# Decoder step with attention and recurrence heads: a new order of weight splits, row loads and the last recurrence step in the projection pass

**Profile.** The page is one execution under the profiler, slowest core; times in us unless marked ns, Lnnn a source line. Parts: engine busy times, 40 slices in busy tenths (PEclk is TensorE's granted clock), DMA queues, the critical chain, the costliest instruction groups (busy, mean ns, idle before and its releaser), DMA issues. The chain is left out here.

```text
span 1601.7 us, 29311 instructions
## 1 busy us (share of the span) xinstructions
PE 1504.3 (94%) x11140; PEld 1210.8 (76%) x11140; DVE 953.1 (60%) x2647; ACT 801.6 (50%) x1120; POOL 450.2 (28%) x572
## 2 busy tenths in 40 slices
PE   6999999997899999999999589999999958999998
PEld 5788888876688888888888467767777746777776
DVE  4423212225577777778777479888888856554432
ACT  4434323334656646656656466666666643432320
POOL 2333233323153654654645300000000012311220
PEclk9999999999899999999999769999999968999999
DMA  8533443253501111111010332110000028865652
GB/s 300 215 119 119 158 158 135 104 195 128 201 30 39 61 41 39 56 41 60 34 41 21 121 110 80 35 43 18 14 15 15 21 83 296 267 218 173 222 163 68
DMA packets 82828, 170.44 MB, mean 106 GB/s; under 512 B 9346, under 2 KB 20354, under 8 KB 82690
## 3 DMA queue, kind: packets, MB, share of 16 engines
q1 hardware_dynamic: 82690, 168.58, 30.7%
HBM read 112.45 MB, written 56.10 MB: 105 GB/s over the span
## 5 line engine op out<-in xcount | busy, mean ns | idle before, releaser
L92 PE MATMUL h_banks<-h_w_hi,h_x_hi 128*128 128x512 f32 x1024 | 410.1, 401 | 32.1 <-DMA h_x_lo<-tmp_xl_s 14.8
L94 PE MATMUL h_banks<-h_w_hi,h_x_lo 128*128 128x512 f32 x1024 | 401.1, 392 | 0.0
L93 PE MATMUL h_banks<-h_w_lo,h_x_hi 128*128 128x512 f32 x1024 | 401.1, 392 | 0.0
L92 PEld LDWEIGHTS h_banks<-h_w_hi,h_x_hi 128*128 128x128 f32 x1024 | 194.0, 189 | 72.6 <-DMA h_x_lo<-tmp_xl_s 15.3
L94 PEld LDWEIGHTS h_banks<-h_w_hi,h_x_lo 128*128 128x128 f32 x1024 | 193.5, 189 | 40.9
L93 PEld LDWEIGHTS h_banks<-h_w_lo,h_x_hi 128*128 128x128 f32 x1024 | 194.0, 189 | 37.4
L154 POOL TENSOR_TENSOR h_stage_or_levels<-h_stage_or_levels,h_qk_or_hgrn 128x128 f32<-128x128 f32 x192 | 132.6, 691 | 241.1 <-ACT h_stage_or_levels L660 241.1
L1349 PE MATMUL p_ops<-p_V,p_WT 128*128 128x128 f32 x1088 | 149.7, 284 | 8.7 <-ACT p_WT L1222 8.3
L1213 ACT ACTIVATE p_scores<-p_scores,p_nmx 128x256 f32<-128x256 f32 (+15 forms) x128 | 153.0, 1196 | 6.0 <-DVE p_nmx L1264 5.8
L1349 PEld LDWEIGHTS p_ops<-p_V,p_WT 128*128 128x128 f32 x1088 | 135.1, 196 | 16.7 <-ACT p_WT L1222 15.6
L743 DVE TENSOR_REDUCE h_ss<-h_xs_sq_or_tok 128x8 f32<-128x512 f32 x34 | 21.8, 681 | 200.3 <-ACT h_xs_sq_or_tok L536 200.2
(11 more groups left out here) (227 smaller groups left out, 2702.9 us busy)
## 6 DMA issues: line engine op xcount, KB each, us to landing
h_stage_or_levels<-in_w_in SPq DMA_DIRECT2D x32, 512.0 KB, 6.0
h_xs_sq_or_tok<-in_xT SPq DMA_DIRECT2D x17, 512.0 KB, 6.1
h_qk_or_hgrn<-in_x SPq DMA_DIRECT2D x17, 512.0 KB, 6.0
tmp_xh_s<-h_x_hi SPq DMA_DIRECT2D x17, 512.0 KB, 3.6
h_x_hi<-tmp_xh_s SPq DMA_DIRECT2D x17, 512.0 KB, 3.7
tmp_xl_s<-h_x_lo SPq DMA_DIRECT2D x16, 512.0 KB, 4.8
h_x_lo<-tmp_xl_s SPq DMA_DIRECT2D x16, 512.0 KB, 4.6
f_xt<-in_x SPq DMA_DIRECT2D x16, 512.0 KB, 4.3
```

The costliest lines, as they stand in the source:

```text
L92: eng.matmul(out, x_hi[:, k, :], w_hi[:, k, :], start=(k == 0), stop=False)
L93: eng.matmul(out, x_hi[:, k, :], w_lo[:, k, :], start=False, stop=False)
L94: mm = eng.matmul(out, x_lo[:, k, :], w_hi[:, k, :], start=False, stop=(k == KD - 1))
```

**Starting point.**

| what | value |
|---|---|
| time, median of 3 (lowest to highest) | 1598.51 us (1597.6 to 1600.57) |
| the profiled execution's own time | 1603.46 us |
| its span in the trace | 1601.7 us |
| PE busy / DVE / ACT / POOL | 1504.3 / 953.1 / 801.6 / 450.2 us |
| mean granted clock of TensorE | 0.967 |
| first matmul of the kernel | 10.06 us |
| first matmul of groups 4 to 7 | 405.19 us |
| last matmuls of the projection pass start | 901.42 us |

**Task.**

```python
h = _rms_norm(x, norm_g)
aq, ak, av, ag, hq, hf, hi, hg = split(h @ w_in)         # eight groups of 512 columns
aq, ak = _rope(_rms_norm(aq, q_norm_g), pos), _rope(_rms_norm(ak, k_norm_g), pos)
f = lb + (1.0 - lb) * sigmoid(hf); logf = log(f); hk = 1.0 - f
def step(S, inp):                                        # per chunk
    b = cumsum(lfc, axis=1)
    att = einsum('bthd,bshd,btshd->bhts', qc, kc, exp(b[:, :, None] - b[:, None]))
    o = einsum('bhts,bshv->bthv', att, vc) + einsum('bthd,bhdv->bthv', qc * exp(b), S)
    S_new = exp(b[:, -1])[..., None] * S + einsum('bshd,bshv->bhdv', kc * exp(b[:, -1:] - b), vc)
r = _rms_norm(o_hgrn, hgrn_norm_g) * silu(hg)
```

**Patch.** Weight pieces of group 3 are issued ahead of the stores of x and of the constants, and rounded and subtracted right behind group 2, whose rounding no longer stands behind the squares of tile 1. The rows of x for the norm (`tokens`) are issued one tile earlier. At the end of the first half the jobs of groups 2 and 3 of tile LAST stand ahead of tile 15's, and pieces of group 5 ahead of tile 15's norms; `again(0)` stands ahead of the stores of tile LAST. In the last recurrence step parts of the products of tile LAST move, and the last gated output multiplies gate by norm weights before it waits for the normalized rows.

```diff
  SyncE
             columns(3)
             tokens(1)
+            for n in range(3 * PIECES, 4 * PIECES):
+                piece(n)
             keep_x(0)
             keep_x(1)
...
-            for n in range(3 * PIECES, 4 * PIECES):
-                piece(n)
             tokens(2)
             for t in range(NP - 1):
...
-                    tokens(t + 1)
+                    if t == 2:
+                        tokens(3)
                     if t == NP - 2:
                         for n in range(4 * PIECES, 5 * PIECES):
                             piece(n)
+                    tokens(t + 2)
                     store_qk(t)
...
             keep_x(LAST)
-            tokens(LAST)
             for n in range(5 * PIECES, 6 * PIECES):
                 piece(n)
+            again(0)
             store_qk(LAST)
             store_v(LAST)
-            for n in range(6 * PIECES, 6 * PIECES + 2):
-                piece(n)
-            again(0)
-            for n in range(6 * PIECES + 2, 7 * PIECES):
+            for n in range(6 * PIECES, 7 * PIECES):
                 piece(n)
  GpSimd
+            def gated_at_the_end(t, pt):
+                g3 = gate[:, pt].rearrange("p (h v) -> p h v", h=H)
+                pool.wait_ge(s["gate"], t + 1)
+                pool.tensor_tensor(g3, g3, ng[:, None, :].broadcast_to([P, H, DV]), ALU.mult).then_inc(s["o_g"], 1)
+                pool.wait_ge(s["o_g"], t + 1)
+                pool.wait_ge(s["o_norm"], t + 1)
+                pool.tensor_tensor(o_out, o_out, gate[:, pt], ALU.mult).then_inc(s["o_out"], 1)
...
-            gated(NP - 1, 1)
+            gated_at_the_end(NP - 1, 1)
  ScalarE
             squares_x(0)
             pieces(1)
+            pieces(2)
             squares_x(1)
-            pieces(2)
+            pieces(3)
             root_x(0)
...
             root_qk(1)
-            pieces(3)
             value_out(0)
...
             root_qk(LAST)
+            pieces(5)
             squares_qk(NP - 1)
             root_qk(NP - 1)
-            pieces(5)
  VectorE (the same two moves)
             pieces(2)
+            pieces(3)
             scale_of_x(0)
...
             norm_qk(1)
-            pieces(3)
...
             norm_qk(LAST)
+            pieces(5)
             sums_qk(NP - 1)
             norm_qk(NP - 1)
-            pieces(5)
  TensorE
             job(0, LAST)
-            for g in range(1, 4):
-                job(g, LAST)
-                job(g, NP - 1)
+            job(1, LAST)
+            job(1, NP - 1)
+            job(2, LAST)
+            job(3, LAST)
+            job(2, NP - 1)
+            job(3, NP - 1)
...
                 group(i, p, 1)
+                if i == LAST:
+                    group(i, p, 3, (0, 1))
                 levels(t, 0)
                 levels(t, 1)
-                group(i, p, 3, (0, 1))
+                group(i, p, 3, (0, 1) if i < LAST else (2,))
                 out_rows(t, pt, 0)
                 head_columns(i, t)
-                group(i, p, 3, (2,))
+                if i < LAST:
+                    group(i, p, 3, (2,))
                 out_rows(t, pt, 1)
...
                 group(i, p, 3, (3,))
-                group(i, p, 2, (0,))
+                group(i, p, 2, (0,) if i < LAST else (0, 1))
                 out_rows(t, pt, 2)
-                group(i, p, 2, (1,))
+                if i < LAST:
+                    group(i, p, 2, (1,))
                 out_rows(t, pt, 3)
-                group(i, p, 2, (2,))
+                if i < LAST:
+                    group(i, p, 2, (2,))
                 gains(t, pt)
-                group(i, p, 2, (3,))
+                group(i, p, 2, (3,) if i < LAST else (2, 3))
```

**Forecast.** TensorE was taken to bound the projection pass up to 650 us, its gains reaching the end unchanged. About 8 us at the start, 18 at the turn and 4.5 in the last step sum to 30.5 us: 1568 us, range 1562 to 1577.

**Effect.** Change in run time: -1.4%.

The changed kernel takes 1575.71 us (median; 1574.18 to 1577.84) against 1598.05 us for the kernel before, 22.3 us less; the ratio is 0.9858, 95% interval 0.9841 to 0.9875. The forecast was 1568 us, 30 us less.

What follows compares the result with a forecast made beforehand.

Steps and rivals of the forecast that it cites:

- The start: Start of the projection pass: both TensorE waits for w_lo, 6.0 us, and most of 3 us of clock loss go; about 8 us.
- The fear that the later stores of x would hold the split of tile 2: Strongest way to no gain: this, with new waits at the turn, gives back all 30 us, 1600 us; 0.02 within 0.2%.
- The turn to groups 4 to 7: Projection pass: earlier rows and reload of x shorten TensorE's waits, with less clock loss; up to 20 us, 18 taken.
- the wait at tile 14: At the turn: rows of x a tile earlier let ScalarE reach tile 14's norm sooner; 3.9 us wait shrinks by 2.5.
- the early reload of x: At the turn: issued behind the last job of tile LAST, it was to remove TensorE's 14.8 us wait.
- That wait: Ahead of the recurrence: gate outputs may become the next wait, so 18 us was taken of up to 20.
- The two jobs of tile 15 that were to cover the reload: At the turn: two jobs of tile 15 follow the reload's issue and cover it; no separate size given.
- The last step: Last recurrence step: filled GpSimd wait, clock kept high and one multiply fewer in the closing chain; about 4.5 us.
- products fill most of the 2.65 us wait for GpSimd: Last recurrence step: products fill most of TensorE's 2.65 us wait; part of about 4.5 us.
- The clock of 0.50 over 5 us: Last recurrence step: the clock, 0.50 over 5 us before, should stay high; part of about 4.5 us.
- the gate: Last recurrence step: one multiply fewer in the closing chain; part of about 4.5 us.

**Why the prediction was right in its direction and too high in its gain.**

The main cause of the 22.3 us is that weights and rows come earlier, in two places of the projection pass. With the start of the change alone, the kernel before became 9.3 us faster (1587.88 against 1597.15 us). With only the loads of rows put back where they were, the changed kernel took 11.0 us more (1586.71 against 1575.71 us), far more than with any other part put back.

**The start: 8 us forecast, 9.3 measured. Right.** The weights of group 2 were to be split ahead of the squares of tile 1, and group 3's loaded ahead of the stores, so that TensorE no longer waits for either. TensorE's two waits for the subtracted weights w_lo, 6.0 us together, went, and the clock stayed at 1.00 where it had been 0.70. The reason was only half told. The split of group 2 stood behind ScalarE's squares of tile 1, which waited 13.97 us for their rows; but with only that order changed the time stayed (ratio 0.9997, interval 0.9975 to 1.0018), because a wait of 4.5 us came back at group 3, whose loads stood behind stores and constants. The gain needs the earlier loads and split of group 3 as well. The fear that the later stores of x would hold the split of tile 2 did not come true: between the first matmul and tile 14 no wait of TensorE is left.

That an engine's program holds all that stands behind a wait is what the trace shows here. The Trainium skill, PSUM — Partial Sum Buffer, Engine vs sequencer instructions, says the same of ScalarE, VectorE and GpSimd, whose queues it calls strict FIFO; by it the squares' wait of 13.97 us falls on all that follows, and the trace agrees: the split of group 2 starts at 36.30 us, right behind those squares.

**The turn to groups 4 to 7: 18 us forecast, 15.4 in the trace, of which the start brings 2.7. Too high, and wrong in what carries it.** With the start alone the first products of the recurrence (`levels`) came 11.1 of the 23.8 us earlier, so 12.7 are left for the turn itself. The prediction gave the earlier rows 2.5 us, for the wait at tile 14, and the rest to the early reload of x, because TensorE's 14.8 us wait named that load. The wait at tile 14 did shrink by 2.5 us, from 3.85 to 1.30, but that is luck: it was 1.88 us with the start alone and 1.55 with the rows put back. With the reload put back alone the kernel took 3.4 us more (1579.15 us), with the rows 11.0. The load was only the last link of a chain: rows of tile LAST, its squares, the split of weight group 4, that of group 5, the value rows and then their store, behind which the reload stood. The same chain goes on to the last gate output, and TensorE waits for that ahead of the recurrence, 13.0 us with the rows put back and 3.6 with the whole change. So an early reload brings TensorE to the next wait of the same chain. That wait was named in the prediction and allowed 2 us; it took 3.6 and 0.8 us, and with it the clock fell to 0.83 over 20 us. The two jobs of tile 15 that were to cover the reload made no difference that the times show: with the old order of jobs the kernel took 1574.90 us. The earlier split of weight group 5, on the same chain, was not put back alone.

**The last step: 4.5 us forecast, 0.5 in the trace. Wrong.** The failed step is "products fill most of the 2.65 us wait for GpSimd". The products of tile LAST that were moved ahead, of the gate group, are accumulated in the bank in which the query group was just formed, and may not start before ScalarE has copied its low rows, VectorE has added them and ScalarE has read the result. Behind `levels`, the products that wait for GpSimd, that was hidden; ahead of them TensorE waited 4.03 us, and `levels` began at 865.12 us. With TensorE's old order in this step and all else changed, they began at 860.41 us, the pass ended 2.7 us earlier and the kernel took 1573.19 us.

The clock of 0.50 over 5 us, which the prediction wanted to win back, was no sure price either. In three other runs with the old order and the same wait, 2.62 to 2.65 us, it stayed at 1.00. So even the 0.5 us is luck of the one profile of the kernel before. From the first `levels` of the recurrence to the barrier it took 468.5 us and the changed kernel 468.0, but two runs that keep the old last step took 466.6 us: against them the new one lost 1.4 us.

What did pay is the gate. With its norm weights multiplied in ahead, one GpSimd multiply of 1.26 us is left behind the normalized rows instead of two. With that and TensorE's old order the same stretch took 465.5 us, 1.1 less than 466.6; the two differ in this step by the multiply alone.

The Trainium skill, Perfetto Trace Analysis, Matmuls, advises that independent groups of matmuls rotate through different PSUM banks, so that one group's eviction overlaps the next one's matmuls. The trace agrees: two groups that shared a bank, one right behind the other, cost the 4.03 us.

**The sum.** 30.5 us were forecast. In the trace 9.4, 15.4 and 0.5 us, less 1.0 for a first matmul that came later in that execution, are the 24.3 us by which the pass ends earlier; 1.9 of them are the clock that fell in the last step of that one profile of the kernel before. The medians differ by 22.3 us. The two spans differ by 28.3 us, but of that 4.0 lie behind the barrier, where nothing was changed.

**What to carry to other kernels.**

A wait names the last link only. Before crediting a load, follow what held its issue, and see what else hangs on the same chain, since that is where TensorE waits next. Where one engine prepares operand after operand, moving the work alone can move the wait to the next operand with all its price, as it did here; look at the next operand's loads too. Before work is moved ahead to fill a wait, look for who still reads the buffer that it writes, and compare that time with the wait. A loss of clock seen in one profile is a chance and not a price: look for it in a second run.

**What the runs showed of the hardware.**

TensorE's clock came back at different times behind the same barrier. Windows of the kernel before, behind its barrier at 911.64 us:

```profile
911.60:945.00 33.40, 26.09 (x108) 17.75 (x108) 19.56 (x62) 15.62 (x40) 0.53 (x1) 0.50 0.43 150
945.00:960.00 15.00, 13.94 (x104) 9.93 (x102) 14.19 (x49) 10.13 (x24) 0.00 (x0) 1.00 0.44 141
```

And of the kernel after, behind 887.38 us:

```profile
887.40:917.70 30.30, 22.50 (x95) 15.18 (x95) 17.04 (x56) 13.81 (x36) 0.50 (x1) 0.52 0.51 165
917.70:936.00 18.30, 16.50 (x122) 11.86 (x124) 17.73 (x57) 13.20 (x29) 0.00 (x0) 1.00 0.35 116
```

About 33 and 30 us at 1.2 GHz, in a stretch whose program is the same. From the barrier to the end the eight profiled kernels took 685.4 to 690.8 us with no pattern by kernel (690.8 with the last step put back, 686.0 for the whole change), so a difference of spans below 5 us says nothing here. Points ahead of the barrier were steadier: the first `levels` came at 419.39 and 419.22 us in two kernels that are alike up to there, though the first matmul alone varied from 10.06 to 11.14 us over the eight.

VectorE's subtractions of four weight pieces took different times in two stretches of the kernel after:

```profile
351.79 4.63 DVE L723 TENSOR_TENSOR h_w_lo<-h_stage_or_levels,h_w_hi 128x1024 fp32r<-128x1024 f32 x4 [5.25 <-ACT h_w_hi L501]
...
362.90 7.67 DVE L723 TENSOR_TENSOR h_w_lo<-h_stage_or_levels,h_w_hi 128x1024 fp32r<-128x1024 f32 x4
```

GpSimd was idle in the first and busy for 7.43 us of the second, which lies on the chain of the turn. The kernel before shows the same, 4.63 us with GpSimd idle and 8.09 with it busy for 7.87. That GpSimd slows VectorE there was not tried.
